# Input loads moved to ScalarE's queue, and modulation chunks moved within the last slots of an expert loop

## The chip, the cores and the metric

The kernel runs on the 8 cores of one Trainium2 chip. Every core works on 32 of the 256 frames, on its own, with its own copy of the weights; nothing is exchanged. The time is the device time in microseconds of the slowest core, for one execution; "before" is the median of three runs.

## The reference

Two layers, each with a token mixer and a channel mixer. Cut to what matters here:

```python
c_act = silu(c)
for l in range(2):
    mod = c_act @ ada_w[l] + ada_b[l]                       # (1, 6 * 1024)
    sh1, sc1, g1, sh2, sc2, g2 = split(mod, 6)
    h = rmsnorm(x, norm1_g[l]) * (1 + sc1) + sh1
    z = h @ w_in[l] + b_in[l]                               # 1024 -> 5120
    y = sigmoid(gA) * conv_branch(z) + sigmoid(gB) * pool_branch(z)
    x = x + g1 * (y @ w_out[l] + b_out[l])
    h = rmsnorm(x, norm2_g[l]) * (1 + sc2) + sh2
    x = x + g2 * peer(h)        # 8 heads x 16 experts of 16384 per frame
return rmsnorm(x, final_g)
```

`peer` finds for each frame 128 experts by two top-16 searches and a joint one, takes a row of 1024 numbers of `peer_u` and one of `peer_v` for each, and adds up `gelu(u . h) * share * v`. All is float32.

## The kernel before, in words

**Work and data.** A core computes its 32 frames and, for the convolution's reach of 30 frames, some before them: 94 frames into layer 0, 64 out of it, 32 out of layer 1. Activations lie with channels on the 128 partitions. All weights come once through a stream of 124 chunks of 1 MB (`STREAM`), each [128, 2048], into a ring of 14 slots (`ring`): `ada` chunks of the modulation matrices (24 a layer, four for each of the six vectors), `w` chunks of the projections, one `pool` and one `keys` chunk a layer. The stream's order is `ORDER`; in layer 1 the ada chunks of SH1, SC1, SH2, G1 and SC2 stand first, then those of GLU0.

**Queues.** SP issues four small inputs (`vecs`, `x_t`, `mask`, `inv`, L336 to L339) and then the ring's chunks in stream order (L350). Ahead of chunk n it waits until TensorE has used chunk n - 14 (`w_mm`). ScalarE starts with `silu(c)` (L443), which waits for all four inputs; TensorE's steps over ada chunks (`ada_step`, L899) wait for that and for their chunk. GpSimd issues one gather of 1 MB for each slot of the expert loop (L426): 128 rows of 8 KB, an expert's u and v, into one of six buffers, after the V matmuls of six slots earlier.

**The expert loop.** A slot is one frame: 62 slots in layer 0, 32 in layer 1. ScalarE makes a selector (L552), TensorE broadcasts the frame's h with it (`broadcast`, L1084, one slot ahead), VectorE multiplies the gathered u rows with it and adds up (L841), ScalarE makes gelu and weight (L565, L572), and TensorE adds the weighted v rows into PSUM (L1102). TensorE's instructions stand in program order. Between them are the steps over ada chunks, by tables: `ADA_STEP[l][i]` is the chunk whose step stands behind slot i's V matmuls. Batches 3, 4 and 5 of modulation vectors are computed in layer 0's loop up to slot 43.

**The last slots of layer 0 and the passage.** `TAIL` holds the eight chunks of batch 6, layer 1's G1 and SC2. Five have their steps behind slots 55, 57, 59, 60 and 61, the sixth stands behind the turn of the loop's sum (`turn(l, PEER_SUM)`, transposes at L953), the seventh ahead of layer 1's first mean and the eighth behind it. Each step frees one ring slot, for a chunk of GLU0 or later. After the turn VectorE adds the sum to x (L855, L859), then come square, mean, root and scale, and layer 1's first projection (L938), whose chunks are in the ring already.

**Names by line.** L350 ring chunk; L426 gather; L841 a slot's dot; L899 ada step (8 matmuls, shown as 16 since float32 takes two passes); L938 projection; L1084 broadcast; L1102 V matmuls.

Of the kernel before, what the change touches and what calls it, by code (L numbers as in the profile page):

```python
# [93 lines left out]
def build(nc, x, vectors, mask_in, inv_in, rows_dram, weights, experts, out):  # L94
    ctx = ExitStack()
    with ctx:
        def sb(name, shape, dt=F32):
            return ctx.enter_context(nc.sbuf_tensor(name, shape, dt))

        def sem(name):  # L100
            return ctx.enter_context(nc.semaphore(name))
# [3 lines left out]
        x_t = sb("x_t", [P, KD, WIN])  # L105
        vecs = sb("vecs", [P, NVEC])
        mask = sb("mask", [P, WIN])
        inv = sb("inv", [P, len(WINDOWS), 64])
# [74 lines left out]
        inputs_in = sem("inputs_in")  # L183
# [64 lines left out]
        def chunk_slot(chunk):  # L248
            return PLACE[chunk] % RING

        def wait_chunk(eng, chunk):

            eng.wait_ge(ring_full[PLACE[chunk] % RING], 16 * (PLACE[chunk] // RING + 1))
# [5 lines left out]
        def tokens_of(l, g):  # L259
            return WIN - (Z0[l] if g in (GLU0, GLU1, ZP) else OUT0[l])  # L260

        def tiles_of(l, g):
            return P // tokens_of(l, g)

        def number(l, g):
            return l * (N_GROUPS + 1) + g
# [4 lines left out]
        def turned(l, g, k):  # L271

            n, q = tokens_of(l, g), tiles_of(l, g)
            if q == 1:
                return ps[:, T_BANK + k // 4, k % 4 * n:(k % 4 + 1) * n]
            part, j = divmod(k, KD // q)
            return ps[:, T_BANK, j * P + part * n:j * P + (part + 1) * n]
# [21 lines left out]
        def slot_of(l, i):  # L299

            half, pair = divmod(i, PAIRS[l])
            return half, pair, FIRST[l] + 2 * pair
# [15 lines left out]
        ADA_STEP, ADA_COPY, ADA_TURN, ADA_TAKE = ([{} for _ in range(DEPTH)] for _ in range(4))  # L318
# [7 lines left out]

        TAIL = [(1, "ada", v, k) for _, v in BATCHES[6] for k in range(STEPS)]
        for i, chunk in zip((55, 57, 59, 60, 61), TAIL):
            ADA_STEP[0][i] = chunk  # L330

        block = ctx.enter_context(nc.Block())

        @block.sync
        def _(sp):
            sp.dma_start(vecs[:, :], vectors[:, :]).then_inc(inputs_in, 16)  # L336
            sp.dma_start(x_t[:, :, :], x[:, :, :]).then_inc(inputs_in, 16)
            sp.dma_start(mask[:, :], mask_in[:, :]).then_inc(inputs_in, 16)
            sp.dma_start(inv[:, :, :], inv_in[:, :, :]).then_inc(inputs_in, 16)  # L339
            for n, chunk in enumerate(STREAM):  # L340
                if n >= RING:

                    old = STREAM[n - RING]
                    if old[1] == "pool":
                        sp.wait_ge(pool_mm, old[0] + 1)
                    elif old[1] == "keys":
                        sp.wait_ge(score_mm, 2 * (old[0] + 1))
                    else:
                        sp.wait_ge(w_mm, W_ORDER[old] + 1)
                sp.dma_start(ring[:, n % RING, :], weights[n]).then_inc(ring_full[n % RING], 16)  # L350
            sp.wait_ge(ln_ready, DEPTH)
            sp.dma_start(rows_in, rows_dram[:, :]).then_inc(rows_given, 16)
            sp.wait_ge(fin_ready, 1)
            sp.dma_start(out[:, :], fin).then_inc(out_done, 16)
            sp.wait_ge(out_done, 16)
# [83 lines left out]
        @block.scalar  # L439
        def _(act):  # L440

            act.wait_ge(inputs_in, 64)
            act.activation(c_act[:, :, :], vecs[:, V_C:V_C + KD].unsqueeze(2).broadcast_to([P, KD, 32]),  # L443
                           ACT.Silu).then_inc(c_ready, 1)
# [433 lines left out]
        def _(pe):  # L878
# [8 lines left out]
            def ada_step(chunk):  # L887

                l, _, v, i = chunk
                b = BATCH[(l, v)]  # L890
                u = BATCHES[b].index((l, v))
                if b and u == 0 and i == 0:

                    pe.wait_ge(mod_taken, b)
                wait_chunk(pe, chunk)
                for k in (2 * i, 2 * i + 1):
                    for q in range(4):
                        w = k % 2 * D + q * 256
                        last = pe.matmul(ps[q * 32:(q + 1) * 32, ADA_BANK, u * 256:(u + 1) * 256], c_act[:, k, :],  # L899
                                         ring[:, chunk_slot(chunk), w:w + 256], start=(k == 0),  # L900
                                         stop=(k == KD - 1 and chunk != STREAM[-1]))
                if chunk == STREAM[-1]:

                    pe.wait_ge(rows_given, 16)
                    pe.wait_ge(token_mean_ready, 1)
                    for r in range(2):
                        last = pe.matmul(ps[:, ADA_BANK, r * 256:(r + 1) * 256], lanes,
                                         rows_in[:, r * 256:(r + 1) * 256], start=(r == 1), stop=True)
                last.then_inc(w_mm, 1)
# [5 lines left out]
            def ada_turn(b):  # L915

                pe.wait_ge(ada_copied, b + 1)
                for j in range(2 * len(BATCHES[b])):
                    last = pe.transpose(ps[:, ADA_BANK, j * P:(j + 1) * P], ada_rows[:, j * P:(j + 1) * P], ident[:, :])
                last.then_inc(ada_turned, 1)  # L920
# [22 lines left out]
            def turn(l, g):  # L943

                n, count, tiles = number(l, g), tokens_of(l, g), tiles_of(l, g)
                pe.wait_ge(group_copied, n + 1)
                if n:

                    pe.wait_ge(group_read, n)
                rows = tiles * count  # L950
                for j in range(KD // tiles):
                    dst = turned(l, g, j) if tiles == 1 else ps[:, T_BANK, j * P:(j + 1) * P]
                    last = pe.transpose(dst, rows_sb[0:rows, n % 2, j * P:(j + 1) * P], ident[0:rows, 0:rows])  # L953
                last.then_inc(group_turned, 1)

            for l in range(DEPTH):
# [72 lines left out]
                if l == DEPTH - 1:  # L1029

                    pe.wait_ge(x_sum, DEPTH)
                    for j in range(KD):
                        q, i = divmod(j, 2)
# [43 lines left out]
                def broadcast(i):  # L1077
                    n = BEFORE[l] + i
                    pe.wait_ge(sel_ready, n + 1)
                    if n >= 2:  # L1080

                        pe.wait_ge(dot_ready, n - 1)
                    for half in range(2):
                        last = pe.matmul(ps[:, CAST_BANK + 2 * (n % 2) + half, :], sel[:, n % 2, :],  # L1084
                                         h_rows[:, half * 512:(half + 1) * 512], start=True, stop=True)
                    last.then_inc(bc_mm, 1)
                pe.wait_ge(rows_ready, l + 1)
                broadcast(0)
                for i in range(TOKENS[l]):
                    n, col = BEFORE[l] + i, slot_of(l, i)[2]  # L1090
                    if i + 1 < TOKENS[l]:
                        broadcast(i + 1)
                    if i in ADA_TURN[l]:
                        ada_turn(ADA_TURN[l][i])

                    pe.wait_ge(wz_ready, n + 1)
                    if n == sum(TOKENS) - 1:

                        pe.wait_ge(last_v_full, 16)
                    for q in range(GROUPS[l]):  # L1100
                        width = D // GROUPS[l]
                        last = pe.matmul(ps[q * s:(q + 1) * s, V_BANK, 0:width], wz[:, n % NWZ, 63 - col:63 - col + s],  # L1102
                                         gather[:, n % GBUF, D + q * width:D + (q + 1) * width], start=(i == 0),
                                         stop=(i == TOKENS[l] - 1))
                    last.then_inc(v_mm, 1)
                    if i in ADA_STEP[l]:
                        ada_step(ADA_STEP[l][i])
                if l == 0:
                    turn(l, PEER_SUM)
                    ada_step(TAIL[5])  # L1110
            pe.wait_ge(squares_ready, 1)
            pe.matmul(ps[:, MEAN_BANK, 0:1], token_mean, squares[:, 0:1], start=True,
                      stop=True).then_inc(mean_mm, 1)
# [2 lines left out]
def build_program(nc):  # L1116
    def given(name, shape):
        return nc.dram_tensor(name, shape, F32, kind="ExternalInput").ap()
    args = [given("in_x", [P, KD, WIN]), given("in_vectors", [P, NVEC]), given("in_mask", [P, WIN]),
            given("in_inv", [P, len(WINDOWS), 64]), given("in_rows", [4, 512]),  # L1120
            given("in_weights", [len(STREAM), P, CHUNK]),
            [given(f"in_experts{l}", [EXPERTS, 2 * D]) for l in range(DEPTH)],
            nc.dram_tensor("out_x", [P, 256], F32, kind="ExternalOutput").ap()]
    build(nc, *args)
# [67 lines left out]
```

## Time and profile before

| | us |
|---|---|
| median of 3 runs (lowest and highest) | 701.9 (701.84, 703.32) |
| profiled execution | 700.79 |
| its span, slowest core (the 8 cores) | 699.0 (694.4 to 699.0) |
| TensorE matmuls busy | 443.1 (63%) |
| VectorE busy | 269.7 (39%) |
| ScalarE busy | 132.2 (19%) |
| GpSimd busy | 112.9 (16%) |
| bytes moved, mean rate | 230.15 MB, 329 GB/s |

The page gives busy time as a share of the span of the slowest core. The DMA row of its slices is the mean busy share of the core's 16 DMA engines, in tenths; "granted clock" is the share of TensorE's full 2.4 GHz that the chip grants in a stretch, 0.50 being 1.2 GHz. The chain of work that ended last is DMA for 67% of the span, 40% of it gathers and 27% the ring.

### The profile page before, as it was taken

To read this page: it belongs to the slowest core of one execution; us is meant where nothing else is said; L and a number is where in the kernel's file an instruction comes from. 1 tells how busy PE (TensorE), PEld (TensorE's weight loads), DVE (VectorE), ACT (ScalarE), POOL (GpSimd) and SP (SyncE) were. 2 spreads that over 40 slices of the span, in tenths; PEclk is the share of its full clock that TensorE was granted. 3 is DMA by queue.
4 is the path that set the end of the run, shared out by engine and by line. 5 is a ranking of instruction groups with operands and counts; after the bars stand their busy time and mean duration, and the time that the engine had idled before them with its cause. 6 is when DMAs were issued, how large, how long until landed. Compare 5 with 4: busy or idle time off the path is not lost.

```text
span 699.0 us, 6993 instructions; the slowest of 8 cores (694.4 to 699.0 us)
## 1 busy us (share of the span) xinstructions
PE 443.1 (63%) x2514; PEld 159.8 (23%) x2514; DVE 269.7 (39%) x585; ACT 132.2 (19%) x437; POOL 112.9 (16%) x147
## 2 busy tenths in 40 slices
PE   2679985765831646566575656666895463565775
PEld 1134321221321111111111212112342132222221
DVE  1025990213298211322223323332394227644343
ACT  3001132302011101111111111112236111322212
POOL 1000050000011211222122312310012002232330
PEclk9999998677875686798879986999998676597555
DMA  8999999999999999999999999997999999999995
GB/s 265 331 340 338 338 338 334 342 335 343 339 335 336 338 340 339 337 341 330 341 340 337 341 334 347 336 327 244 319 338 346 350 348 311 329 336 347 344 334 184
DMA packets 32297, 230.15 MB, mean 329 GB/s; under 512 B 3716, under 2 KB 3972, under 8 KB 4488
## 3 DMA queue, kind: packets, MB, share of 16 engines
q1 hardware_dynamic: 18584, 131.14, 55.0%
q0 software_dynamic: 13680, 98.57, 42.0%
q8 instruction: 20, 0.33, 0.2%
q14 instruction: 13, 0.11, 0.1%
HBM read 229.57 MB, written 0.13 MB: 329 GB/s over the span
## 4 chain that ended last, share of the span: by engine, by line
DMA 67%; PE 17%; DVE 9%; issue 3%; ACT 2%; DVEq 1%; SPq 1%; POOL 0%; ACTq 0%; POOLq 0%
DMA gather<-in_experts,idx 40%; DMA ring<-in_weights 27%; PE ps L938 9%; PE ps L1102 4%; DVE product L841 2%; PE ps L899 1%; PE ps L1084 1%; ACT wz L572 1%; SPq L350 1%; ACT acts L565 1%; PE ps L953 0%; DVE parts L797 0%; DVE top_i L734 0%; DVE top_i L742 0%; DVE rows_sb L735 0%
## 5 line engine op out<-in xcount | busy, mean ns | idle before, releaser
L841 DVE SCALAR_TENSOR_TENSOR product<-gather,ps 128x1024 f32<-128x1024 f32 x94 | 114.8, 1221 | 233.5 <-DMA gather<-in_experts,idx 224.3
L1102 PE MATMUL ps<-gather,wz 128*32 128x256 f32 (+1 forms) x504 | 111.8, 647 | 130.6 <-ACT wz L572 130.5
L938 PE MATMUL ps<-ring,gather 128*32 128x256 f32 (+2 forms) x768 | 147.8, 557 | 33.6 <-DMA ring<-in_weights 22.4
L426 POOL DMA_INDIRECT gather<-in_experts,idx x93 | 87.3, 939 | 403.5 <-PE ps L1102 254.7
L1084 PE MATMUL ps<-h_rows,sel 128*128 128x512 f32 x188 | 87.0, 554 | 0.0
L899 PE MATMUL ps<-ring,c_act 128*32 128x256 f32 x768 | 69.5, 498 | 15.5 <-DMA ring<-in_weights 15.5
L938 PEld LDWEIGHTS ps<-ring,gather 128*32 128x32 f32 (+2 forms) x768 | 51.3, 142 | 119.3 <-issue 82.9
L565 ACT ACTIVATE acts<-dots 128x1 f32<-128x1 f32 x94 | 19.1, 203 | 290.6 <-DVE product L841 290.6
L1102 PEld LDWEIGHTS ps<-gather,wz 128*32 128x32 f32 (+1 forms) x504 | 19.8, 141 | 180.9 <-ACT wz L572 178.8
L1084 PEld LDWEIGHTS ps<-h_rows,sel 128*128 128x128 f32 x188 | 36.6, 242 | 71.8 <-ACT sel L552 41.7
L485 ACT ACTIVATE rows_sb<-ps 128x512 f32<-128x512 f32 (+2 forms) x21 | 12.3, 586 | 171.8 <-PE ps L938 167.9
L899 PEld LDWEIGHTS ps<-ring,c_act 128*32 128x32 f32 x768 | 24.7, 132 | 66.3 <-issue 35.0
L572 ACT ACTIVATE wz<-gate_w,acts 128x2 f32<-128x2 f32 x94 | 27.8, 296 | 7.2 <-issue 0.7
L666 DVE TENSOR_TENSOR product<-gather,vecs 128x992 f32<-128x992 f32 x24 | 28.7, 1236 | 1.0
L669 DVE TENSOR_REDUCE gather<-product 128x32 f32<-128x992 f32 x24 | 27.3, 1181 | 0.9
L552 ACT ACTIVATE sel<-ident 128x128 fp32r<-128x128 f32 x94 | 27.3, 293 | 0.0
L386 POOL TENSOR_TENSOR gather<-gather,mask 128x376 f32<-128x376 f32 (+1 forms) x4 | 4.2, 1038 | 123.7 <-ACT gather L492 123.7
L1052 PE MATMUL ps<-ident,pick_idx 128*64 128x31 f32 (+1 forms) x16 | 1.7, 289 | 30.6 <-DVE pick_idx L803 30.6
L885 PE MATMUL ps<-red,mean_w 128*128 128x64 f32 (+2 forms) x16 | 4.9, 401 | 25.3 <-DVE red L620 25.3
L594 DVE COPY product<-ps 128x512 f32<-128x512 f32 (+1 forms) x8 | 4.7, 586 | 32.5 <-PE ps L899 31.1
L953 PE MATMUL ps<-ident,rows_sb 128*128 128x128 f32 (+1 forms) x82 | 13.5, 288 | 5.3 <-ACT rows_sb L485 3.6
L459 ACT ACT_TABLE_LOAD x11 | 14.1, 1283 | 0.4
(138 smaller groups left out, 217.1 us busy)
## 6 DMA issues: line engine op xcount, KB each, us to landing
ring<-in_weights SPq DMA_DIRECT2D x124, 1024.0 KB, 33.0
gather<-in_experts,idx POOLq DMA_INDIRECT x93, 18.1
vecs<-in_vectors SPq DMA_DIRECT2D x1, 400.0 KB, 3.5
x_t<-in_x SPq DMA_DIRECT2D x1, 376.0 KB, 4.1
inv<-in_inv SPq DMA_DIRECT2D x1, 128.0 KB, 5.0
out_x<-gather SPq DMA_DIRECT2D x1, 128.0 KB, 1.7
mask<-in_mask SPq DMA_DIRECT2D x1, 47.0 KB, 4.3
gather<-in_experts,idx_single POOLq DMA_INDIRECT x2, 14.1
```

What stands on the lines that cost most here:

```text
L426: pool.indirect_dma_start(gather[:, n % GBUF, :], None, experts[l][:, :], bass.IndirectOffsetOnAxis(ap=idx[:, half, pair:pair + 1], axis=0 ...
L459: act.activation(scrap[:, :], eps[:, :], func)
L552: act.activation(sel[:, n % 2, :].rearrange("p (a b) -> p a b", a=2), ident2[:, m:m + 2].unsqueeze(2).broadcast_to([P, 2, 64]), ACT.Copy). ...
L565: act.activation(acts[:, i:i + 1], dots[:, i:i + 1], ACT.Gelu)
L572: act.activation(wz[:, n % NWZ, 63:65], gate_w[:, half, pair, :], ACT.Copy, scale=acts[:, i:i + 1]).then_inc(wz_ready, 1)
L666: dve.tensor_tensor(taps[b], windows, w.unsqueeze(1).broadcast_to([P, CONV_T, TAPS]), ALU.mult)
L669: dve.tensor_reduce(conv[:, j, t:t + CONV_T], taps[b], axis=AX.X, op=ALU.add)
L841: dve.scalar_tensor_tensor(product[:, 0, :].rearrange("p (b n) -> p b n", b=2), gather[:, n % GBUF, 0:D].rearrange("p (b n) -> p b n", b=2 ...
L899: last = pe.matmul(ps[q * 32:(q + 1) * 32, ADA_BANK, u * 256:(u + 1) * 256], c_act[:, k, :], ring[:, chunk_slot(chunk), w:w + 256], start= ...
L938: last = pe.matmul(ps[part * count:(part + 1) * count, bank, 0:width], src[:, k, at_:at_ + count], ring[:, slot, w:w + width], start=(k == 0),
L1084: last = pe.matmul(ps[:, CAST_BANK + 2 * (n % 2) + half, :], sel[:, n % 2, :], h_rows[:, half * 512:(half + 1) * 512], start=True, stop=True)
L1102: last = pe.matmul(ps[q * s:(q + 1) * s, V_BANK, 0:width], wz[:, n % NWZ, 63 - col:63 - col + s], gather[:, n % GBUF, D + q * width:D + (q ...
```

## The change

Two parts. The four small inputs are issued by ScalarE, at the head of its program, and SP begins with the ring. And the first five TAIL chunks leave slots 55, 57, 59, 60 and 61, behind the V matmuls, for slots 59 (one), 60 (two) and 61 (two), ahead of the wait for the slot's weights; the sixth goes from behind the turn to ahead of it. The stream's order, the bytes and the results stay.

```diff
         TAIL = [(1, "ada", v, k) for _, v in BATCHES[6] for k in range(STEPS)]
-        for i, chunk in zip((55, 57, 59, 60, 61), TAIL):
-            ADA_STEP[0][i] = chunk
+        TAIL_AT = {59: TAIL[0:1], 60: TAIL[1:3], 61: TAIL[3:5]}
...
         @block.sync
         def _(sp):
-            sp.dma_start(vecs[:, :], vectors[:, :]).then_inc(inputs_in, 16)
-            sp.dma_start(x_t[:, :, :], x[:, :, :]).then_inc(inputs_in, 16)
-            sp.dma_start(mask[:, :], mask_in[:, :]).then_inc(inputs_in, 16)
-            sp.dma_start(inv[:, :, :], inv_in[:, :, :]).then_inc(inputs_in, 16)
             for n, chunk in enumerate(STREAM):
...
         @block.scalar
         def _(act):
 
+            act.dma_start(vecs[:, :], vectors[:, :]).then_inc(inputs_in, 16)
+            act.dma_start(x_t[:, :, :], x[:, :, :]).then_inc(inputs_in, 16)
+            act.dma_start(mask[:, :], mask_in[:, :]).then_inc(inputs_in, 16)
+            act.dma_start(inv[:, :, :], inv_in[:, :, :]).then_inc(inputs_in, 16)
             act.wait_ge(inputs_in, 64)
...
                     if i in ADA_TURN[l]:
                         ada_turn(ADA_TURN[l][i])
+                    if l == 0:
+                        for chunk in TAIL_AT.get(i, ()):
+                            ada_step(chunk)
 
                     pe.wait_ge(wz_ready, n + 1)
...
                     if i in ADA_STEP[l]:
                         ada_step(ADA_STEP[l][i])
                 if l == 0:
+                    ada_step(TAIL[5])
                     turn(l, PEER_SUM)
-                    ada_step(TAIL[5])
```

TensorE, from the broadcast for slot 59 to layer 1's first projection, before (`ps<-h_rows,sel` is a broadcast, `ps<-gather,wz` a slot's V matmuls, `ps<-ring,c_act` steps over ada chunks, 8 matmuls each, `ps<-ident,rows_sb` the turn):

```order
L1084 MATMUL ps<-h_rows,sel 128x512 x2
L1102 MATMUL ps<-gather,wz 64x512 x2
L899 MATMUL ps<-ring,c_act 32x256 x8
L1084 MATMUL ps<-h_rows,sel 128x512 x2
L1102 MATMUL ps<-gather,wz 64x512 x2
L899 MATMUL ps<-ring,c_act 32x256 x8
L1102 MATMUL ps<-gather,wz 64x512 x2
L899 MATMUL ps<-ring,c_act 32x256 x8
L953 MATMUL ps<-ident,rows_sb 128x128 x4
L899 MATMUL ps<-ring,c_act 32x256 x16
L885 MATMUL ps<-red,mean_w 128x64
L899 MATMUL ps<-ring,c_act 32x256 x8
```

The same engine after the change, from the broadcast for slot 60, ahead of slot 59's V matmuls:

```order
L1083 MATMUL ps<-h_rows,sel 128x512 x2
L898 MATMUL ps<-ring,c_act 32x256 x8
L1104 MATMUL ps<-gather,wz 64x512 x2
L1083 MATMUL ps<-h_rows,sel 128x512 x2
L898 MATMUL ps<-ring,c_act 32x256 x16
L1104 MATMUL ps<-gather,wz 64x512 x2
L898 MATMUL ps<-ring,c_act 32x256 x16
L1104 MATMUL ps<-gather,wz 64x512 x2
L898 MATMUL ps<-ring,c_act 32x256 x8
L952 MATMUL ps<-ident,rows_sb 128x128 x4
L898 MATMUL ps<-ring,c_act 32x256 x8
L884 MATMUL ps<-red,mean_w 128x64
```

Six steps that stood behind the V matmuls of slots 55 to 61 and behind the turn now stand ahead of those of slots 59 to 61 and of the turn. The broadcasts keep their places.

ScalarE at the head of its program after the change; before, the rows of the four DMAs stood at the head of SP's:

```order
L437 DMA vecs<-in_vectors 128x800
L438 DMA x_t<-in_x 128x752
L439 DMA mask<-in_mask 128x94
L440 DMA inv<-in_inv 128x256
L442 ACT_TABLE_LOAD
L442 ACTIVATE c_act<-vecs 128x256
L458 ACT_TABLE_LOAD
```

The four issues stand ahead of ScalarE's first table load and of its wait for the inputs; the first row of SP is now the ring's.

## Rows read from the trace of the kernel before

**Rows 1.** The cores: span and mean granted TensorE clock.

```profile
core 6: 699.0 us, clock 0.808
```

**Rows 2.** The page's slices: DMA busy tenths in 40 slices of the span.

```profile
DMA  8999999999999999999999999997999999999995
```

**Rows 3.** Windows of core 6: stretch, busy times, granted clock, DMA share, GB/s.

```profile
8.00:478.00 470.00, 298.25 (x1404) 101.76 (x1404) 168.27 (x349) 75.06 (x254) 71.25 (x78) 0.84 1.00 337
478.00:492.00 14.00, 11.13 (x100) 3.91 (x100) 4.98 (x8) 4.23 (x11) 0.00 (x0) 0.88 0.65 221
492.00:690.00 198.00, 130.50 (x994) 53.21 (x994) 92.28 (x217) 48.09 (x164) 39.24 (x49) 0.73 0.99 336
```

**Rows 4.** DMA queues, 468 to 484 us: packets, MB, share of 16 engines.

```profile
q1 hardware_dynamic: 303, 2.22, 41.5%
q0 software_dynamic: 266, 1.88, 32.7%
```

**Rows 5.** Timeline of VectorE, the dots of slots 58, 59 and 61 (start, duration).

```profile
470.65 1.22 DVE L841 SCALAR_TENSOR_TENSOR product<-gather,ps 128x1024 f32<-128x1024 f32 x1 [3.28 <-DMA gather<-in_experts,idx]
...
476.55 1.22 DVE L841 SCALAR_TENSOR_TENSOR product<-gather,ps 128x1024 f32<-128x1024 f32 x1 [4.67 <-DMA gather<-in_experts,idx]
...
483.91 1.22 DVE L841 SCALAR_TENSOR_TENSOR product<-gather,ps 128x1024 f32<-128x1024 f32 x1 [1.22 <-DMA gather<-in_experts,idx]
```

**Rows 6.** Timeline of TensorE: steps of slots 57 and 59, a broadcast, V matmuls.

```profile
469.03 1.07 PE L899 MATMUL ps<-ring,c_act 128*32 128x256 f32 x16
...
472.53 1.08 PE L1102 MATMUL ps<-gather,wz 128*64 128x512 f32 x4 [1.76 <-ACT wz L572]
473.54 0.73 PE L1084 MATMUL ps<-h_rows,sel 128*128 128x512 f32 x2
478.44 1.76 PE L1102 MATMUL ps<-gather,wz 128*64 128x512 f32 x4 [4.16 <-ACT wz L572]
480.13 1.94 PE L899 MATMUL ps<-ring,c_act 128*32 128x256 f32 x16
...
485.79 1.08 PE L1102 MATMUL ps<-gather,wz 128*64 128x512 f32 x4 [0.37 <-ACT wz L572]
```

**Rows 7.** Windows of 2 us in the passage: core 6, core 6, core 7.

```profile
480.00:482.00 2.00, 2.00 (x19) 0.61 (x17) 0.54 (x1) 0.00 (x0) 0.00 (x0) 0.50 0.19 78
...
484.00:486.00 2.00, 1.63 (x20) 0.61 (x20) 1.14 (x2) 0.50 (x2) 0.00 (x0) 1.00 0.97 410
...
484.00:486.00 2.00, 2.00 (x30) 1.08 (x32) 0.22 (x1) 1.78 (x2) 0.00 (x0) 1.00 0.54 184
```

**Rows 8.** Timeline, start: SP, ScalarE and TensorE up to the eighth chunk.

```profile
0.76 0.38 SPq L336 DMA_DIRECT2D vecs<-in_vectors  x1
...
2.61 5.57 SPq L350 DMA_DIRECT2D ring<-in_weights  x9
...
7.20 0.41 ACT L443 ACTIVATE c_act<-vecs 128x256 f32<-128x256 f32 x1 [5.17 <-DMA inv<-in_inv]
...
12.23 3.92 PE L899 MATMUL ps<-ring,c_act 128*32 128x256 f32 x32
17.28 1.93 PE L899 MATMUL ps<-ring,c_act 128*32 128x256 f32 x16 [1.13 <-DMA ring<-in_weights]
...
33.01 1.94 PE L899 MATMUL ps<-ring,c_act 128*32 128x256 f32 x16 [1.56 <-DMA ring<-in_weights]
```

**Rows 9.** The start, 2 to 8 us: window, and packets and MB.

```profile
2.00:8.00 6.00, 0.00 (x0) 0.00 (x0) 0.42 (x2) 0.81 (x3) 1.07 (x10) 1.00 0.90 250
...
DMA packets 632, 1.50 MB, mean 250 GB/s; under 512 B 192, under 2 KB 320, under 8 KB 563
```

**Rows 10.** Windows over the passage: first and last of cores 4 to 7.

```profile
474.00:494.00 20.00, 15.17 (x128) 5.68 (x130) 9.48 (x21) 6.21 (x14) 0.00 (x0) 0.85 0.80 256
...
474.00:494.00 20.00, 15.27 (x128) 5.67 (x130) 8.69 (x19) 5.80 (x13) 0.00 (x0) 0.86 0.83 286
```

**Rows 11.** DMA queues, 455 to 468 us: the gathers' queue alone.

```profile
q0 software_dynamic: 572, 4.16, 98.2%
```

## Prediction

> **What bounds the kernel now.** I read the cores first: core 6 has the longest span, 699.0 us [rows 1]. Its profiled execution took 700.79 us, 1.1 us under the median of the three runs (701.9), so a difference worked out on the trace is taken off 700.79 and carried over to 701.9. Next the slices of the span: the DMA row stands at 9 of 10 everywhere but in the first slice, in one slice near 480 us and in the last [rows 2]. So the 16 DMA engines are the bound. The windows put numbers to it: 8 to 478 us at a busy share of 1.00 and 337 GB/s, 492 to 690 us at 0.99 and 336 GB/s, and between them 14 us at 0.65 and 221 GB/s [rows 3]. The change moves no bytes in or out. In such a kernel a microsecond is won where a DMA engine that stood idle gets work, and nowhere else; an engine's own work counts only through the moment at which it frees a ring slot or a gather buffer. Two places have idle DMA that the change touches: the start and the passage between the layers. What is won at either reaches the end whole, since behind each the DMA stays at 0.99 or more until the last gathers.
>
> The passage: after the last gather of layer 0 is issued, four gathers are still under way at 468 us, and the two chunks freed in slots 55 and 57 come in beside them. Between 468 and 484 us the weights' queue moves 2.22 MB and the gathers' 1.88 MB [rows 4]. The gathers' dots show how this stretches them: VectorE starts on slots 58, 59 and 61 at 470.65, 476.55 and 483.91 us, each right behind a DMA, with up to 4.67 us of idle time [rows 5]. TensorE stands behind them, so its next chunk step, in slot 59, comes only at 480.13 us, 11.1 us after that of slot 57, and it takes 1.94 us where the same 16 instructions took 1.07 [rows 6]: the granted clock is 0.50 there, the 1.2 GHz level, after TensorE had been idle for 4.16 us ahead of slot 59's matmuls [rows 6, 7]. With all slots full and the gathers drained, the DMA moves 78 GB/s at 480 to 482 us [rows 7]. That hole is 14 x (1 - 221/337) = 4.8 us of full-rate work on core 6 [rows 3].
>
> **The start.** SP issues the four inputs from 0.76 us on and the first ring chunk at 2.61 us, 0.46 us for each [rows 8]. From 2 to 8 us the DMA is busy 0.90 of the time, 0.6 us idle, and moves only 1.50 MB [rows 9], which at 337 GB/s is 4.45 us of work: 1.55 us lie between the two, the idle time and the low rate of small packets. After the change SP's first ring chunk is issued where vecs was, 1.85 us earlier, and 8 KB packets stand beside the small ones from the beginning. Bounds: nothing (the input packets take their engine time anyway), and 1.55 us (large packets fill all that the small ones leave). I take 0.9 us, the 0.6 us of idle time and a third of the rest. By a rule of the Trainium skill, DMA: Bandwidth & Descriptors, section "Issuing engines are not separate DMA queues", a second issuing engine saves only the sequencer's time to issue, since all transfers share the same engines. By it the start would give the idle 0.6 us and no more, and the sum below would be 0.3 us smaller.
>
> The price of sharing: the inputs land later. Before, the last one's data are used by ScalarE at 7.20 us and TensorE's first chunk step is at 12.23 us [rows 8]. Its cover is large: TensorE waits for the ring before every step from the third chunk on, 1.13 us ahead of that and 1.56 us ahead of the eighth, which starts at 33.01 us [rows 8]. Started at 17.2 us, eight steps of 1.94 us end at 32.7 us if all chunks are there, before the eighth chunk lands. No slot has to be free before chunk 15, at some 45 us. ScalarE's four issues (4 x 0.46 = 1.8 us) stand ahead of a table load and a wait for these same inputs. Cost: nothing. If the cover were gone, it would cost what passes 33 us, not the 5 us.
>
> **The passage.** Removed: the steps in slots 55 and 57. Their two refills (2 x 1 MB) no longer run beside the last gathers. On the slowest DMA engine slot 61 arrived at 483.9 us [rows 5], 15.9 us after 468; by then each engine had its share of 3.3 gathers and 2 refills, 3.0 us per share. Two fewer give 6 us: slot 61 lands at about 477.8 us. Slot 58 comes at about 469.3 (half of its 2.65 us after 468 was shared), then 472.4 and 475.4. The mean engine has 1.88 MB of gathers left, 5.6 us, and runs dry at 473.6; so the fastest does at about 469.4.
>
> Added: one step in slot 59, two in 60, two in 61, all ahead of the slot's own matmuls, and one ahead of the turn instead of behind it. With 1.9 us from a dot's start to its matmuls (470.65 to 472.53, [rows 5, 6]) TensorE does slot 58 at 471.2 to 472.3, the broadcast (0.73 us, [rows 6]) to 473.0, the first step to 474.1. From the step that ended at 482.07 to a full-rate DMA at 484 us [rows 6, 7] took some 1.8 us, so the first refill flows at 475.9. Until then engines that run dry between 469.4 and 477.8 idle on the mean 6.5 x 6.5 / (2 x 8.4) = 2.5 us. The next two steps end at 477.1 and 478.2, those of slot 61 by 481.4, and with 3.1 us of DMA work per refill they follow one another without a hole; I add 0.4 us for small ones. So 2.9 us are lost in place of 4.8: 1.9 us are won on core 6. What stands queued behind the steps is the slot's V matmuls and, through them, the turn and layer 1's start: slot 61's matmuls come at 481.4 us where they were at 485.79 [rows 6], and the turn waits for ScalarE's copy anyway, which covers the sixth step. Even a later turn would cost nothing at once: eight freed slots are 25 us of DMA work. The other cores lose less: the rates of cores 4 to 7 from 474 to 494 us are 256 GB/s on the first and 286 on the last [rows 10] and on the mean of the four 271, or 3.9 us of 20 lost. 1.9 x 3.9 / 4.8 = 1.6 us, which I take, bounded by nothing and by the whole 3.9 us.
>
> **Sum.** 0.9 + 1.6 = 2.5 us: 700.79 becomes 698.3 us on the profiled execution, 701.9 becomes **699.4 us** on the median. Differences within 0.2% (1.4 us) are about what a measurement of this kernel can't tell from none; the line to faster is at 700.5.
>
> **The rivals.** (B) *Both holes close.* If the first refill catches the laggards' gathers and the large packets fill the start, 1.55 + 3.9 = 5.45 us go: 696.5 us. For it: the rate of a core can pass 337 GB/s for a while, 410 on core 6 at 484 to 486 us [rows 7]. Against it: the first step can't precede slot 58's matmuls, and the mean engine is dry 2.3 us before its refill flows. 0.14.
>
> (C) *The hole only moves.* It is now at 480 to 484 us; it would stand at 470 to 476, when refills no longer fill the DMA engines that are ahead, and as wide. Only the start's 0.6 us stay: 701.3 us. For it: 1.88 MB left at 468 with four gathers unfinished means that the DMA engines are about two gathers apart, so most of them run dry well before slot 61 lands. Also, while core 6 ran at 410 GB/s, core 7 stood at 184 [rows 7]: part of a core's hole is its neighbour's fast spell, and closing one takes from the other. The Trainium skill's HBM Reference, section "Specifications (TRN2)", says that the two cores of a pair share their memory's bandwidth and that one alone goes above its share; the trace agrees, 410 and 184 GB/s in the same two microseconds. 0.28.
>
> (D) *The steps stand in the way: slower.* If the drained gathers come no sooner than now (slot 59 at 476.5) and TensorE has fallen to 1.2 GHz, two steps of 1.94 us stand ahead of slot 60's matmuls and two ahead of slot 61's. Then the first refill fills 475.9 to 479 us, the next flows at 484, and the half of 468 to 475.9 us that refills used to fill is empty: 4 us there and 4.5 us at 479 to 484, 8.5 us in place of 4.8. Less the 0.9 us of the start that is +2.8: 704.7 us. It decides where the second refill flows later than about 482 us. Against it: from 455 to 468 us the gathers' queue alone takes 98% of the DMA engines [rows 11], so gathers without refills beside them are faster. 0.10.
>
> **How the numbers follow.** Forecast 0.48 (its own range 698.4 to 700.4), B 0.14, C 0.28, D 0.10. Faster by over 0.2%: forecast and B, 0.62; within: C, 0.28; slower: D, 0.10. The range 697.2 to 702.0 takes in the forecast, C with the start's gain gone, and the near part of B; it leaves out D and the rest of B.
>
> **What would show it.** In the changed profile: the ring's first issue before 1 us, the DMA at 0.95 or more from 2 to 8 us, ScalarE's first activation at 9 to 12 us with the eighth chunk step at 32 to 33; the first step of slot 59 some 6 us earlier, at about 473; slot 61's dot by 478; the weak window shorter, with at most 3 us lost on core 6; TensorE's granted clock 1.00 through it. Wrong would be: dots of slots 59 to 61 as far apart as now, an equal hole a few us earlier, or an eighth chunk step later than 34 us.

## The result, and the profile after

The changed kernel takes 700.23 us (median of 8 runs, 698.33 to 701.46) where the kernel before, on the same chip, takes 702.68 us: a ratio of 0.9956, 95% interval 0.9942 to 0.9969. The forecast was 699.4 us and 2.5 us of gain; the medians lie 2.45 us apart, the ratio says 3.1.

The slowest core of the profiled execution (700.16 us) is core 5, with a span of 698.4 us and a mean granted clock of 0.763. The DMA row of its slices is the answer to [rows 2]: the weak slice near 480 us is an 8 where it was a 7.

```profile
DMA  8999999999999999999999999998999999999994
```

The passage on that core, in windows (stretch, busy times of the engines, granted clock, DMA share, GB/s), against [rows 3, 7]:

```profile
470.00:472.00 2.00, 2.00 (x22) 0.71 (x18) 1.11 (x1) 0.00 (x0) 0.00 (x0) 1.00 0.68 262
472.00:474.00 2.00, 1.48 (x13) 0.41 (x6) 0.77 (x3) 0.70 (x3) 0.00 (x0) 1.00 0.34 143
474.00:476.00 2.00, 2.00 (x33) 1.02 (x33) 0.75 (x3) 0.50 (x2) 0.00 (x0) 1.00 0.94 299
```

The hole stands at 470 to 474 us, earlier and narrower, and the granted clock stays at 1.00 through it. VectorE's dots of slots 58 to 61, the answer to [rows 5]:

```profile
467.64 1.22 DVE L840 SCALAR_TENSOR_TENSOR product<-gather,ps 128x1024 f32<-128x1024 f32 x1 [2.79 <-DMA gather<-in_experts,idx]
...
470.89 1.22 DVE L840 SCALAR_TENSOR_TENSOR product<-gather,ps 128x1024 f32<-128x1024 f32 x1 [2.03 <-DMA gather<-in_experts,idx]
...
473.35 1.22 DVE L840 SCALAR_TENSOR_TENSOR product<-gather,ps 128x1024 f32<-128x1024 f32 x1 [1.23 <-DMA gather<-in_experts,idx]
...
475.83 1.22 DVE L840 SCALAR_TENSOR_TENSOR product<-gather,ps 128x1024 f32<-128x1024 f32 x1 [1.25 <-DMA gather<-in_experts,idx]
```

They follow each other at 2.5 to 3.3 us instead of up to 5.9, and slot 61's is 8.1 us earlier than on core 6 before; on the mean of the eight cores it is 6.2 us earlier (475.6 against 481.8). TensorE's timeline, against [rows 6]:

```profile
471.19 1.07 PE L898 MATMUL ps<-ring,c_act 128*32 128x256 f32 x16
472.78 1.08 PE L1104 MATMUL ps<-gather,wz 128*64 128x512 f32 x4 [0.52 <-ACT wz L571]
...
474.45 1.93 PE L898 MATMUL ps<-ring,c_act 128*32 128x256 f32 x32
...
477.32 1.93 PE L898 MATMUL ps<-ring,c_act 128*32 128x256 f32 x32
479.19 1.08 PE L1104 MATMUL ps<-gather,wz 128*64 128x512 f32 x4
```

Slot 59's step starts at 471.19 us, the later ones follow almost without a pause, and slot 61's V matmuls come at 479.19 where they were at 485.79.

The start holds the surprise. ScalarE's timeline, and TensorE's, against [rows 8]:

```profile
21.74 0.41 ACT L442 ACTIVATE c_act<-vecs 128x256 f32<-128x256 f32 x1 [17.03 <-DMA inv<-in_inv]
```

```profile
26.77 9.25 PE L898 MATMUL ps<-ring,c_act 128*32 128x256 f32 x128
```

The inputs are issued as early as before (0.75 us against 0.76) and land 14 us later: ScalarE has them at 21.74 us, not at 7.20. All eight first chunk steps then run in one piece, from 26.77 to 36.02 us. The DMA queues of 8 to 22 us (packets, MB, share of the 16 engines; q10 is ScalarE's) show why:

```profile
q1 hardware_dynamic: 530, 3.87, 82.4%
q10 hardware_dynamic: 449, 0.59, 16.8%
```

The inputs' queue gets a sixth of the DMA engines' time. From 2 to 8 us it had 27.0%. Yet the two queues send nearly the same number of packets: 449 against the ring's 530 here, and 127 against 137 from 2 to 8 us. What differs is the time of one packet: 0.824 x 14 x 16 / 530 = 0.35 us of an engine for a ring packet, and 0.168 x 14 x 16 / 449 = 0.08 us for one of the inputs. The same shows elsewhere: from 3 to 20 us, on four cores in each of four profiles with moved inputs, ScalarE's queue has 539 to 560 packets and the ring's 551 to 600. So the two queues share nearly by packets and not by time.

To see where the DMA stands still on all cores I worked out, for every profile of this study, the sum of length x (1 - DMA share) over three stretches, as the mean of the eight cores:

| profile | 0 to 8 us | 470 to 498 us | 582 to 590 us | sum, us |
|---|---|---|---|---|
| before | 2.5 | 4.0 | 0.2 | 6.7 |
| the change | 2.1 | 1.5 | 0.1 | 3.7 |
| the change, second and third profile | 2.1, 2.2 | 2.7, 3.4 | 0.3, 0.2 | 5.1, 5.8 |
| inputs only | 2.1 | 5.1 | 0.2 | 7.4 |
| steps only | 2.5 | 2.0 | 0.5 | 5.0 |
| steps from slot 58, two profiles | 2.1, 2.1 | 0.4, 0.6 | 1.5, 0.7 | 4.0, 3.4 |
| steps behind the V matmuls | 2.1 | 4.6 | 0.0 | 6.7 |
| inputs later | 2.0 | 2.1 | 0.5 | 4.6 |
| ring waits for the inputs | 4.3 | 1.7 | 0.1 | 6.1 |
| steps from slot 57 | 2.0 | 2.8 | 0.4 | 5.2 |
| steps in 58, 60, 61 | 2.1 | 1.8 | 0.2 | 4.2 |

In the change's first profile 0.3 us of idle time are gone at the start (2.45 to 2.13 before rounding) and 2.5 us at the passage. The passage differs from one profile of the same kernel to the next by up to 1.9 us, so single profiles tell its size no better than that. A profiled execution can also lie off the median of its kernel: those of inputs only and of the change's third profile took 1.5 and 2.1 us more than their medians, that of the second kernel from slot 58 took 1.7 us less.

### The profile page after: what moved, and what is told of

The parts are those of the page before. It is cut to its first block, busy times and chain, and to the rows that moved or that the text cites. A ratio compares the mean times of both kernels' runs of the same rounds, so it can differ in the third digit from the quotient of the medians.

```text
span 698.4 us, 6993 instructions; the slowest of 8 cores (692.0 to 698.4 us)
## 1 busy us (share of the span) xinstructions
PE 460.6 (66%) x2514; PEld 166.9 (24%) x2514; DVE 269.2 (39%) x585; ACT 132.3 (19%) x437; POOL 112.9 (16%) x147
## 4 chain that ended last, share of the span: by engine, by line
DMA 62%; PE 23%; DVE 7%; issue 3%; ACT 2%; DVEq 1%; SPq 1%; POOL 0%; ACTq 0%; POOLq 0%
DMA gather<-in_experts,idx 40%; DMA ring<-in_weights 18%; PE ps L937 12%; PE ps L1104 4%; PE ps L898 3%; DMA inv<-in_inv 3%; DVE product L840 2%; PE ps L1083 1%; PE ps L952 1%; ACT wz L571 1%; SPq L345 1%; DVE red L619 1%; ACT acts L564 0%; POOL gather L421 0%; PE ps L1025 0%
## 5 line engine op out<-in xcount | busy, mean ns | idle before, releaser
L1104 PE MATMUL ps<-gather,wz 128*32 128x256 f32 (+1 forms) x504 | 117.5, 675 | 118.8 <-ACT wz L571 118.5
L937 PE MATMUL ps<-ring,gather 128*32 128x256 f32 (+2 forms) x768 | 165.0, 598 | 25.0 <-DMA ring<-in_weights 14.5
L1083 PE MATMUL ps<-h_rows,sel 128*128 128x512 f32 x188 | 89.0, 566 | 0.0
L937 PEld LDWEIGHTS ps<-ring,gather 128*32 128x32 f32 (+2 forms) x768 | 56.0, 150 | 120.9 <-issue 96.1
L898 PE MATMUL ps<-ring,c_act 128*32 128x256 f32 x768 | 62.1, 466 | 2.3 <-DMA ring<-in_weights 2.2
L619 DVE TENSOR_REDUCE red<-gather 128x64 f32<-128x512 f32 (+2 forms) x8 | 7.5, 943 | 24.2 <-ACT gather L449 21.3
L652 DVE SCALAR_TENSOR_TENSOR gather<-ps,vecs,gather 128x94 f32<-128x94 f32 (+1 forms) x16 | 3.7, 293 | 30.4 <-POOL gather L381 30.3
## 6 DMA issues: line engine op xcount, KB each, us to landing
inv<-in_inv ACTq DMA_DIRECT2D x1, 128.0 KB, 19.6
```

The source lines that it names most:

```text
L937: last = pe.matmul(ps[part * count:(part + 1) * count, bank, 0:width], src[:, k, at_:at_ + count], ring[:, slot, w:w + width], start=(k == 0),
```

## The experiments

Eleven runs, in three sittings, each on one chip of its own; ratios are to the kernel before, run in the same sitting. A ratio's distance from 1 is given in us as a share of the time before.

**Each half alone.** Inputs only, the kernel before with its four input loads moved:

```diff
-            sp.dma_start(vecs[:, :], vectors[:, :]).then_inc(inputs_in, 16)
...
         @block.scalar
         def _(act):
 
+            act.dma_start(vecs[:, :], vectors[:, :]).then_inc(inputs_in, 16)
...
```

> Only the first half of the change: the four inputs by ScalarE's queue, the chunk steps in their old slots. Theory A (each half fills its own DMA hole, and the halves add): in the changed kernel's profile the eight cores moved 0.34 MB more by 80 us than before, 1.0 us of work at 337 GB/s, so 0.7 to 1.2 us under the kernel before, ratio 0.9985; the first chunk step again near 26 us and the hole at 478 to 492 us as in the kernel before. Rival B (the late inputs, with the eighth chunk step ending 1.1 us later than before, eat what the ring won): ratio 1.000 or above.

Ratio 0.9990 (0.9976 to 1.0004), 0.7 us. The median is theory A's, but the interval holds 1, so no gain at all (B's 1.000) is not excluded. In its profile the start's idle time is the change's (2.1 us), and the passage's is that of the kernel before or more (5.1).

Steps only (the change's `TAIL_AT` with the inputs by SP):

> Only the second half: the chunk steps in slots 59 to 61 and ahead of the turn, the inputs by SP as before. Theory A: by the rates at 464 to 494 us (mean of the cores 292 GB/s before, 313 or 314 in the changed kernel) 1.9 us of work, so 1.6 to 2.2 us under before, ratio 0.997. Rival B: this half carries all of the change's 3.1 us, ratio 0.9956. Rival C (filling a hole takes from the neighbour): under 0.7 us, ratio 0.999 or more.

Ratio 0.9979 (0.9963 to 0.9995), 1.5 us: faster, as A said, and just under its 1.6 to 2.2 us. B (all of 3.1 us) lies just outside the interval and C's 0.9990 inside, so this run alone does not exclude C. The two halves add to 2.2 us, and the whole change measured 0.9956, 0.9973 and 0.9959 in its three comparisons, 1.9 to 3.1 us.

**The place within the slot.** The change with

```diff
-                    if l == 0:
-                        for chunk in TAIL_AT.get(i, ()):
-                            ada_step(chunk)
                     pe.wait_ge(wz_ready, n + 1)
...
                     last.then_inc(v_mm, 1)
+                    if l == 0:
+                        for chunk in TAIL_AT.get(i, ()):
+                            ada_step(chunk)
...
-                    ada_step(TAIL[5])
                     turn(l, PEER_SUM)
+                    ada_step(TAIL[5])
```

> The changed kernel with the same steps in the same slots, but behind each slot's V matmuls, and the sixth behind the turn. Tells the slot from the place within it. Theory A: the gathers are freed as in the change, but each refill flows later by the slot's wait for its weights and V matmuls, 1 to 3 us, and the last ones later too: 0.5 to 1.5 us more are lost than in the change, ratio 0.997 to 0.9975. Rival E (only the gathers' freedom counts, the place does nothing): ratio as the change, 0.9956. Rival F (the place is all of it): ratio as inputs alone, 0.9985.

Ratio 1.0000 (0.9985 to 1.0015): worse than A asked, and at F's end, all of the passage's gain gone. On its slowest core, in windows:

```profile
472.00:474.00 2.00, 1.60 (x8) 0.49 (x6) 0.68 (x2) 0.70 (x3) 0.00 (x0) 1.00 0.65 274
474.00:476.00 2.00, 2.00 (x20) 0.71 (x18) 1.23 (x2) 0.09 (x1) 0.00 (x0) 1.00 0.16 66
476.00:478.00 2.00, 1.55 (x13) 0.49 (x16) 0.86 (x1) 0.41 (x2) 0.00 (x0) 1.00 0.38 82
```

Slot 61's dot comes at 474.8 to 478.3 us on the eight cores, as early as in the change's three profiles (472.7 to 478.9), so the gathers are as free. But the refills flow later, the first of them here:

```profile
473.34 1.08 PE L1101 MATMUL ps<-gather,wz 128*64 128x512 f32 x4 [0.40 <-ACT wz L571]
474.35 1.07 PE L898 MATMUL ps<-ring,c_act 128*32 128x256 f32 x16
```

Its step starts at 474.35, behind slot 59's V matmuls. On the mean of the eight cores it starts at 473.9 us, where the change's three profiles have 470.0, 471.9 and 470.9. The steps of slots 60 and 61 start later by about as much (476.9 and 479.8 us against 474.2 and 477.1 on the mean of those three), and the sixth by 2.2 us. So the run tells the place within the slot from the slot, but not the first step from the other five. The hole moves from 476 to 488 us (before) to 470 to 480 us and is as wide: 4.6 us against 4.0. This is rival C of the prediction, made to happen: freeing the gathers alone wins nothing that can be measured; what wins is that the refills come before the gathers have run out.

**An earlier first refill.**

```diff
-        TAIL_AT = {59: TAIL[0:1], 60: TAIL[1:3], 61: TAIL[3:5]}
+        TAIL_AT = {58: TAIL[0:1], 59: TAIL[1:2], 60: TAIL[2:3], 61: TAIL[3:5]}
```

> The changed kernel with the first three steps one each in slots 58, 59 and 60 (two in 61), so that the first refill flows some 3 us earlier. Theory A: what is left of the hole stands at 470 to 474 us, before the first refill (DMA share 0.68 and 0.34 on core 5 of the changed kernel, 2 us lost); an earlier refill fills about 1 us of it, ratio to before 0.994 to 0.9945, 0.5 to 1.3 us under the change. Rival D (the refill runs beside the last gathers and stretches them, as the two refills of the kernel before did): slot 61's dot 1.5 to 3 us later than in the changed kernel and no gain, ratio 0.9955 to 0.997.

Ratio 0.9943 (0.9924 to 0.9963), inside A's range, and both mechanisms are seen: the passage's idle time is down to 0.4 us, and slot 61's dot is at 477.7 to 482.5 us, about 4 us later than in the change, which cost nothing. But a second hole opened, between the last ring chunks and layer 1's first gathers. On core 1:

```profile
582.00:590.00 8.00, 2.87 (x22) 2.16 (x16) 4.80 (x27) 1.13 (x2) 3.10 (x4) 0.50 0.44 148
```

The ring is nearly through with its work (0.31 MB in 584 to 588 us on that core), and the first gather waits until 586.08 us for its indices, the end of layer 1's top-16 chain. So I ran it again beside the change, with a kernel between the two:

> The kernel with single steps in slots 58, 59, 60 and two in 61 again, now beside the change on one chip. Its first run closed the passage's hole (321 and 338 GB/s at 470 to 478 and 478 to 486 us on the mean core, 282 and 328 in the change) but showed a new one at 582 to 590 us (share 0.80 and 0.78), between the last ring chunks and layer 1's first gathers. Theory A (what the ring gains early is in part idle time there): within 0.7 us of the change, ratio to before 0.995 to 0.997. Rival G (the first run's 0.9943 stands, the passage is all that counts): 1.2 us or more under the change.

> The change itself, on the same chip, to read the other two against: ratio 0.9955 to 0.9975.

> The change with only its first step moved, from slot 59 to slot 58: one refill flows beside the last gathers instead of the two or three of the other kernel. Theory A: slot 61's dot between those of the two (475 to 479 us), the hole at 470 to 474 us half filled, layer 1's first gather no later than in the change, so 0 to 1 us under the change, ratio 0.994 to 0.997. Rival D (each refill beside the last gathers costs what it brings): as the change or above it.

From slot 58 again: 0.9943 (0.9930 to 0.9957), 698.24 us; the change 0.9959 (0.9946 to 0.9972), 699.02; the kernel between 0.9953 (0.9938 to 0.9968), 698.63, with slot 61's dot at 476.1 to 479.0. The order is that of the passage's idle time (0.6, 3.4 and 1.8 us). Not all of the first run came again: from slot 58, slot 61's dot was now at 473.7 to 478.8 us, 1.2 us later than in the change on the mean of the cores and not 4, and the second hole was half as wide (0.7 us). So the kernel between did not have its dots between those of the two, as its theory A asked; its first gather of layer 1 was no later than the change's, as asked (582.8 us against 584.4 on the mean core). From slot 58 is 0.8 us under the change by the medians, 1.1 us by the ratios, between A's 0.7 and G's 1.2, with intervals that overlap; that it beats the kernel before by 0.6% is measured twice, that it beats the change is likely and not shown.

**Further that way.** One step in each slot from 57 on (`TAIL_AT = {57: TAIL[0:1], 58: TAIL[1:2], 59: TAIL[2:3], 60: TAIL[3:4], 61: TAIL[4:5]}`):

> The change with one step ahead of the V matmuls in each of slots 57 to 61. With the first in slot 58 the hole was closed (331 GB/s on the mean core from 464 to 494 us). Theory A: there is nothing left to win, as the run with the first in slot 58 within 0.15%, ratio 0.9935 to 0.9955; the last gathers are stretched further, slot 61's dot near 482 us, and hidden. Rival D (stretched gathers push the passage out): 1 us or more slower than with slot 58, ratio 0.996 or above.

Ratio 0.9984 (0.9974 to 0.9994): theory A failed and D held. The interval stands clear of both runs from slot 58 (0.9943). Against the change on that chip (0.9973) it is 0.8 us more, with intervals that overlap. Slot 61's dot is at 482.1 to 486.8 us, and layer 1's first projection starts at 494.9 to 499.0, 7 to 10 us later than in the change's profile on that chip (487.7 to 489.2). The slots freed early have been refilled by then, and the DMA stands again, on core 1:

```profile
490.00:494.00 4.00, 3.95 (x38) 1.42 (x36) 0.92 (x2) 2.08 (x3) 0.00 (x0) 0.72 0.23 82
```

**The late inputs, made later.** ScalarE's four issues behind a wait for the ring's fourth chunk (`act.wait_ge(ring_full[3], 16)`):

> The change with ScalarE's four issues held back until the ring's fourth chunk has landed, some 13 us. Doubles the suspected cost, the late inputs: TensorE's first chunk step moves from 26 to about 38 us and the eighth ends at about 48 instead of 36. Theory A (only the DMA's idle time counts, and the ring's chunks already issued cover the late start): within 0.15% of the change, ratio to before 0.994 to 0.997. Rival B (lateness costs): up to 12 us, ratio above 1.000.

The first step moved further than expected, because the inputs again took 19 us to land; ScalarE's and TensorE's timelines:

```profile
38.78 0.41 ACT L443 ACTIVATE c_act<-vecs 128x256 f32<-128x256 f32 x1 [17.55 <-DMA inv<-in_inv]
```

```profile
43.82 9.19 PE L899 MATMUL ps<-ring,c_act 128*32 128x256 f32 x128
```

Ratio 0.9966 (0.9954 to 0.9978), against the change's 0.9973 (0.9958 to 0.9987) on the same chip. Inputs that land 17 us later still cost nothing that can be measured. B falls. The reason is in the windows of that core: the DMA stays busy while TensorE catches up with the ring, from before its first step to behind its eighth, which ends at 53.01 us:

```profile
42.00:56.00 14.00, 10.48 (x134) 5.43 (x134) 3.03 (x7) 1.82 (x3) 0.00 (x0) 1.00 0.99 334
```

**The ring waits for the inputs** (`sp.wait_ge(inputs_in, 64)` ahead of SP's first chunk):

> The change with SP waiting for all four inputs before its first ring chunk: the inputs have the DMA engines to themselves and the ring's packets start some 1.5 us after their landing. Theory A (the start's gain is DMA time): the DMA idles about 2 us more than in the kernel before and 3 us more than in the change, so 2.5 to 3.5 us over the change, ratio to before 0.9995 to 1.001, although the inputs land at 7 us instead of 22. Rival B (early inputs are worth something): ratio 0.998 or less.

Ratio 0.9995 (0.9982 to 1.0007). ScalarE has the inputs at 6.81 us; from 0 to 8 us the slowest core's DMA does little:

```profile
0.00:8.00 8.00, 0.00 (x0) 0.00 (x0) 0.41 (x2) 2.46 (x3) 2.36 (x20) 1.00 0.46 124
```

B falls by its bound: what early inputs bring, if anything, does not make up for the idle DMA. The ratio is in A's range, but the distance to the change on the same chip is 0.22%, 1.5 us (2.4 by the medians), under the 2.5 to 3.5 expected; 2.2 us more are idle in 0 to 8 us. They are still there at the passage: slot 61's dot is 1.9 us later than in the change's profile on that chip (478.7 us against 476.9 on the mean of the cores).

The change itself in that sitting:

> The change itself once more, on the same chip as the three others, to read them against: ratio 0.995 to 0.997.

0.9973, in its range.

**All together.** In each sitting, the profiled execution's time rises with the sum of idle time in the table: 699.93, 702.04, 703.99 and 705.33 us for 4.0, 5.0, 6.7 and 7.4; 701.31 to 704.01 for 4.6 to 6.1, with the two lowest (4.6 and 5.1 us) the wrong way round by 0.5 us; 696.51, 698.55 and 701.13 for 3.4, 4.2 and 5.8. The slope is over 1, near 1.6 in the first sitting (5.4 us of time for 3.4 of idle); why a microsecond costs more than one was not settled. The medians keep nearly the same order: 700.30, 702.28, 703.99 and 703.82 us in the first sitting, 701.90, 702.25, 702.91 and 704.61 in the second, 698.24, 698.63 and 699.02 in the third. This is a correlation over few profiles and not a measurement of each hole.

A second figure goes with it. Layer 1's first gather is issued at 581.0 to 588.3 us in the 13 profiles (mean of the eight cores), and each profiled execution takes 115.4 to 117.1 us more than that. So most of what a kernel wins or loses is decided by then: the kernel before has 585.4 us, the change 583.3, 585.7 and 584.4, the steps behind the V matmuls 587.8, and the two profiles from slot 58 583.9 and 581.0.

## Why the prediction was right, and where it missed

**The bound** held as far as these runs show it: no bytes changed, and the time went with the idle DMA time. The DMA was at a share of 1.00 from 8 to 464 us on nearly every core in the profile after too.

**The start, 0.9 us forecast, 0.7 measured** (0.9990, with an interval that reaches 1). The size agrees, though the run alone does not show that there is a gain; that the ring waiting for the inputs is slower (0.9995 against 0.9973) speaks for one. The idle time of 0 to 8 us fell by only 0.3 us, but the cores moved 201 GB/s there instead of 182, 0.15 MB more or 0.45 us of work at 337 GB/s, and 0.34 MB more by 80 us.

"An eighth chunk step later than 34 us" is one of the signs that the prediction names for being wrong, and it came. The price stayed at nothing all the same. Of the two covers that the prediction names, the first (eight steps fit before the eighth chunk lands) was gone, and by the prediction what passes 33 us would then have been paid, some 3 us. It was not, since the second cover is the one that counts: no ring slot has to be free before chunk 15, at some 45 us, and until then the chunks already issued feed the DMA engines. With inputs another 17 us later the DMA still stood at 0.99 past that moment. That the sum took no harm from the wrong share is due to this room and not to the working.

By the Trainium skill, DMA: Bandwidth & Descriptors, section "Issuing engines are not separate DMA queues", a second issuing engine saves only the time to issue. The run's 0.7 us agrees with the 0.6 us worked out beside that rule as well as with my 0.9.

**The passage, 1.6 us forecast, 1.5 measured** (0.9979). Slot 61 was to land at about 477.8 us; its dot was at 473.9 to 477.3 on the eight cores, so freed gathers are a little quicker than the 3.0 us per share of the working. On core 5 the first step was to end at 474.1 and ended at 472.26; the refill was to flow at 475.9 and the DMA was back at 0.94 by 474 to 476. Both came about 2 us earlier than worked out, and in the width of the hole that cancels, which was not foreseen and is luck. The working was made for core 6, where the hole was to shrink to 2.9 us. There 470 to 498 us hold 5.0 us of idle time before, and 0.3, 2.5 and 2.2 us in the change's three profiles. On the mean of the eight cores 3.9 us were to become 2.3; they became 1.5, 2.7 and 3.4. One slip is in the sum: 1.9 x 3.9 / 4.8 is 1.54, taken as 1.6. The granted clock stayed at 1.00 from 468 to 480 us on seven of the eight cores, as said.

**The rivals.** B (both holes close, 696.5 us) did not come; the kernel with steps from slot 58 closed the passage's hole, and a further one at 582 to 590 us stood against part of that. The start's idle time stayed at 2.1 us. C was the sharpest: the hole does move, to 470 to 474 us, and with the steps behind the V matmuls it moves whole. In the change it moved and shrank. The case hung on that: on steps that start some 3 us earlier. D (slower, by steps in the way on a slow clock) did not come. Slower than from slot 58 came by another road, from slot 57, where the refills stretch the gathers and the passage ends late; that this is slower than the change itself is likely and not shown.

**The size.** 2.5 us forecast; 2.45 by the medians, 3.1 by the ratio, and 1.9 and 2.9 in the two repeats. The kernel from slot 58, 0.57% under the kernel before in both its runs, has the lowest ratio of the study.

## What to carry to other kernels

When the DMA engines are the bound, list the stretches in which they idle, and judge an edit by what it makes them do there; how late a small input landed or how many matmuls stood ahead of a wait mattered here only through that. A prefetch placed near the end of a gather loop has a window. Too early, it stretches the last gathers and leaves nothing to fetch at the turn (slot 57); too late, the gathers run out first (behind the V matmuls). Here a few microseconds lay between the two. And when one hole is closed, look for the next place where the early work must wait.

## What had not been expected of the hardware

- The queue of the small inputs (rows of 376 to 3200 bytes) beside that of the ring (rows of 8 KB) got nearly as many packets and far less than half of the DMA engines' time: 27.0% at 2 to 8 us, 16.8% at 8 to 22 us. The last of the four inputs, 0.97 MB together, landed 19.6 us after its issue, where it took 5.0 us ahead of the ring's chunks on SP's queue. Who moves small loads off a busy queue can gain DMA time and still get the data later.
- TensorE's first eight chunk steps took 1.93 us each when they came one by one behind the ring [rows 8] and 9.25 / 8 = 1.16 us each in one piece, though the granted clock reads 1.00 in the one stretch and 0.99 in the other (before, then after):

```profile
20.00:32.00 12.00, 7.73 (x64) 2.37 (x64) 0.00 (x0) 0.00 (x0) 0.00 (x0) 1.00 0.99 339
```

```profile
28.00:36.00 8.00, 8.00 (x120) 3.88 (x112) 0.00 (x0) 0.72 (x2) 0.00 (x0) 0.99 0.99 335
```

  The 1.93 us are what a step takes in the passage at a granted clock of 0.50 [rows 6, 7]. So this column alone did not tell the speed of that stretch, which has gaps between the steps. What sets the slower speed there was not tried.
